# Eight places for whole weight slabs in the second layer's expert stage, in place of six

### What is the reference?

```python
def grouped_moe(h, router_w, router_b, wg, wu, wd):
    N = h.shape[0]
    scores = jax.nn.sigmoid((h @ router_w).astype(jnp.float32))
    ...
    combine = jnp.sum(jax.nn.one_hot(idx, N_EXPERTS, dtype=jnp.float32) * w[..., None], axis=1)
    y = jnp.zeros((N, h.shape[1]), jnp.float32)
    for e in range(N_EXPERTS):
        a = jax.nn.silu(h @ wg[e]) * (h @ wu[e])
        y = y + combine[:, e:e + 1] * (a @ wd[e]).astype(jnp.float32)
    return y.astype(h.dtype)
```

### What does the change do?

Two more places are made for whole slabs. The arena now holds four (from column 4608 on), `actT` one, the ring's first place one, `rows` one, and the ring's second place one. What lay there moves: an expert's small buffers (`xc`, `sgl_s`, `act_s`, `y_s`) to the first three modulation rows in `mod`, `acT` to the end of the arena, the four reloaded row tiles `xe_s` to the ring's second place. SyncE issues four slabs instead of three after the output projection's input is ready, then one after the router's last logits, one once the ring's last slab is used, one behind the row tiles, and the eighth when the row tiles have been turned and copied. A scratch output of ScalarE moves to another part of the arena.

```diff
-        wtmp, junk2 = arena[:, 0:512], arena[:, 8192:9216]
+        wtmp, junk2, junk3 = arena[:, 0:512], arena[:, 8192:9216], arena[:, 1024:2048]
...
-        xe_s = [arena[:, 4608 + D * t:4608 + D * t + D] for t in range(4)]
         flat = ring[:].rearrange("p a b -> p (a b)")
-        xc = flat[:, SLAB:SLAB + 1024].rearrange("p (b k s) -> p b k s", b=2, k=KD)
-        acT = flat[:, SLAB + 1024:SLAB + 1536].rearrange("p (b k s) -> p b k s", b=2, k=KF)
-        sgl_s, act_s = flat[:, SLAB + 2048:SLAB + 2560], flat[:, SLAB + 2560:SLAB + 3072]
-        y_s = flat[:, SLAB + 3072:SLAB + 4096].rearrange("p (b n) -> p b n", b=2)
-        whole = ([arena[:, 9216 + SLAB * i:9216 + SLAB * i + SLAB] for i in range(3)]
-                 + [actT[:].rearrange("p a b -> p (a b)"), rows[:].rearrange("p a b -> p (a b)"), flat[:, 0:SLAB]])
+        xe_s = [flat[:, SLAB + D * t:SLAB + D * t + D] for t in range(4)]
+        take = cut(mod[:].rearrange("p a b -> p (a b)"), 0)
+        xc = take(1024).rearrange("p (b k s) -> p b k s", b=2, k=KD)
+        sgl_s, act_s = take(512), take(512)
+        y_s = take(1024).rearrange("p (b n) -> p b n", b=2)
+        acT = arena[:, 20992:21504].rearrange("p (b k s) -> p b k s", b=2, k=KF)
+        whole = ([arena[:, 4608 + SLAB * i:4608 + SLAB * i + SLAB] for i in range(4)]
+                 + [actT[:].rearrange("p a b -> p (a b)"), flat[:, 0:SLAB], rows[:].rearrange("p a b -> p (a b)"), flat[:, SLAB:2 * SLAB]])
...
+        ws = [(s, 16 * NE) for s in ml] + [(S[n], 16 * NT) for n in ("xl0", "xl1")]
...
-                        sp.dma_start(whole[i % 6], src).then_inc(ml[i % 6], 16)
+                        sp.dma_start(whole[i % 8], src).then_inc(ws[i % 8][0], 16)
 
                     sp.wait_ge(S["omix"], NT + tiles_of(1))
-                    for i in range(3):
+                    for i in range(4):
                         whole_loaded(i)
                     slabs(RING_LOOP[1])
                     sp.wait_ge(S["lpt"], NT + tiles_of(1))
-                    whole_loaded(3)
+                    whole_loaded(4)
+                    sp.wait_ge(S["slab_used"], RING_LOOP[1])
+                    whole_loaded(5)
                     sp.wait_ge(S["scat"], 16 * 2 * (NT + tiles_of(1)))
                     for t in range(4):
                         sp.dma_start(xe_s[t], X_s[t * P:(t + 1) * P, :]).then_inc(es[t], 16)
-                    whole_loaded(4)
-                    sp.wait_ge(S["slab_used"], RING_LOOP[1])
-                    for i in range(5, len(SLABS)):
-                        if i >= 6:
-                            e, m = SLABS[i - 6]
-                            sp.wait_ge(S["c_dn" if m == 2 else "c_gu"], e + 1)
+                    whole_loaded(6)
+                    sp.wait_ge(S["x_tile"], sorted_tiles(0) + 4)
+                    whole_loaded(7)
+                    for i in range(8, len(SLABS)):
+                        e, m = SLABS[i - 8]
+                        sp.wait_ge(S["c_dn" if m == 2 else "c_gu"], e + 1)
                         whole_loaded(i)
...
-                        pe.wait_ge(ml[i % 6], 16 * (NE + i // 6 + 1))
-                        return whole[i % 6].rearrange("p (k n) -> p k n", k=KF if m == 2 else KD)
+                        landed_in, loads = ws[i % 8]
+                        pe.wait_ge(landed_in, loads + 16 * (i // 8 + 1))
+                        return whole[i % 8].rearrange("p (k n) -> p k n", k=KF if m == 2 else KD)
...
-                    E.step(A(junk2, x_sb[:, (i if l == 0 else 2 * i), :], ACT.Square, accum_out=ss[:, i:i + 1]), "sqs")
+                    E.step(A(junk3, x_sb[:, (i if l == 0 else 2 * i), :], ACT.Square, accum_out=ss[:, i:i + 1]), "sqs")
```

### Where does the old version spend its time?

The page is one execution under the profiler, slowest core; times in us unless marked ns, Lnnn a source line. Parts: engine busy times, 40 slices in busy tenths (PEclk is TensorE's granted clock), DMA queues, the critical chain, the costliest instruction groups (busy, mean ns, idle before and its releaser), DMA issues.

```text
span 1297.6 us, 14779 instructions
## 1 busy us (share of the span) xinstructions
PE 1084.8 (84%) x5678; PEld 737.8 (57%) x5678; DVE 684.6 (53%) x873; ACT 503.8 (39%) x648; POOL 189.6 (15%) x186
## 2 busy tenths in 40 slices
PE   4899979879988899999999668878789597888872
PEld 3688835555456788888887657754454432222320
DVE  0536297792154599999997455566943310000012
ACT  2533246630032788888885344234502110000001
POOL 0001070531003000000000202053600100000001
PEclk9899979998997999999999879889999799999996
DMA  9331335224136799999995603053555589999993
GB/s 380 151 130 66 121 155 195 99 97 194 66 148 244 272 376 415 389 410 395 397 399 233 244 21 149 33 204 130 195 194 216 238 350 427 426 428 428 426 413 114
DMA packets 39673, 323.33 MB, mean 249 GB/s; under 512 B 4768, under 2 KB 7072, under 8 KB 15792
## 3 DMA queue, kind: packets, MB, share of 16 engines
q1 hardware_dynamic: 32272, 297.14, 57.2%
q0 software_dynamic: 7328, 25.20, 5.0%
HBM read 300.28 MB, written 22.05 MB: 248 GB/s over the span
## 4 chain that ended last, share of the span: by engine, by line
PE 32%; DMA 17%; DVE 12%; issue 6%; ACT 3%; POOL 2%; SPq 0%; POOLq 0%; ACTq 0%; DVEq 0%; PEldq 0%
PE banks L1031 15%; DMA actT<-in_moe_w_up 11%; PE banks L1094 6%; DVE arena L1501 3%; PE banks L940 2%; DMA arena<-in_moe_w_down 2%; DMA ring<-in_w_in 1%; PE banks L790 1%; PE banks L788 1%; DVE arena L1703 1%; DVE w_lo L1861 1%; POOL expert_in L601 1%; PE banks L1114 1%; DMA arena<-expert_in 1%; DMA expert_out<-ring 1%
## 5 line engine op out<-in xcount | busy, mean ns | idle before, releaser
L1861 DVE TENSOR_TENSOR w_lo<-arena,w_hi 128x2048 fp32r<-128x2048 f32 x96 | 215.9, 2285 | 16.0 <-ACT w_hi L1163 15.9
L1163 ACT ACTIVATE w_hi<-arena 128x2048 fp32r<-128x2048 f32 x96 | 183.9, 1919 | 56.2 <-DMA arena<-in_moe_w_up 14.9
L1031 PE MATMUL banks<-w_hi,xs 128*128 128x512 f32 x512 | 165.5, 394 | 0.6 <-DVE xs L1867 0.6
L1094 PE MATMUL banks<-arena,ring 128*64 128x512 f32 x272 | 124.6, 649 | 13.1 <-DMA actT<-in_moe_w_up 10.5
L1163 ACT ACTIVATE arena<-banks 128x512 f32<-128x512 f32 (+3 forms) x108 | 60.2, 569 | 165.8 <-PE banks L921 28.0
L1936 DVE COPY ring<-banks 128x256 f32<-128x256 f32 x16 | 6.8, 425 | 194.3 <-PE banks L1103 194.3
L1031 PEld LDWEIGHTS banks<-w_hi,xs 128*128 128x128 f32 x512 | 96.4, 188 | 20.2 <-DVE xs L1867 0.8
L1031 PE MATMUL banks<-w_lo,xs 128*128 128x512 f32 x256 | 99.8, 390 | 0.0
L940 PE MATMUL banks<-ring,actT 128*128 128x512 f32 x192 | 85.8, 608 | 1.9 <-ACT actT L1163 1.3
L1031 PE MATMUL banks<-w_hi,acs 128*128 128x512 f32 x256 | 84.7, 398 | 2.5 <-DVE acs L1879 1.8
L1094 PE MATMUL banks<-ring 128*64 128x512 f32 x112 | 59.5, 693 | 21.8 <-DMA arena<-in_moe_w_up 21.8
(11 more groups left out here) (228 smaller groups left out, 2062.1 us busy)
## 6 DMA issues: line engine op xcount, KB each, us to landing
ring<-in_w_mod SPq DMA_DIRECT2D x20, 2048.0 KB, 7.5
arena<-in_moe_w_gate SPq DMA_DIRECT2D x32, 1024.0 KB, 7.3
arena<-in_moe_w_up SPq DMA_DIRECT2D x32, 1024.0 KB, 7.8
arena<-in_moe_w_down SPq DMA_DIRECT2D x32, 1024.0 KB, 6.6
arena<-in_moe_w_gate SPq DMA_DIRECT2D x9, 2048.0 KB, 18.5
ring<-in_w_in SPq DMA_DIRECT2D x8, 2048.0 KB, 7.2
arena<-in_moe_w_up SPq DMA_DIRECT2D x8, 2048.0 KB, 21.3
actT<-in_moe_w_up SPq DMA_DIRECT2D x8, 2048.0 KB, 23.0
```

Source lines behind the costliest of these rows:

```text
L1031: last = mm(bank, act2[:, a, ka, :], w[b][:, k, 512 * h:512 * h + 512], start=(ka == 0 and a + b == 0), stop=(ka == kk - 1 and a == 1))
L1094: last = mm(ps[e % 2][64 * m:64 * m + 64, :], xc[:, e % 2, k, :], w[m][:, k, :], start=(k == 0), stop=(k == KD - 1))
L1163: return A(o, i, ACT.Copy)
L1861: v.tensor_tensor(w_lo[:, i % 6], raw[:, i % 6, :], w_hi[:, i % 4].bitcast(f32), ALU.subtract).then_inc(S["w_rest"], 1)
```

### How fast was the old version?

| | before |
|---|---|
| median of 3 runs | 1299.35 us (1295.58 to 1304.2) |
| the profiled execution's own time | 1299.31 us |
| its span | 1297.6 us |
| TensorE busy | 84% of the span |
| VectorE busy | 53% |
| ScalarE busy | 39% |
| GpSimd busy | 15% |
| bytes moved by DMA | 323.33 MB, mean 249 GB/s |

### Did it help?

Change in run time: -0.62%.

Over 16 runs each the changed kernel takes 1296.05 us (1288.56 to 1299.81) and the kernel before 1303.11 us (1295.58 to 1307.32). The ratio is 0.9938, 95% interval 0.992 to 0.9957. That is 8.1 us of 1303.11 (1303.11 x 0.0062), between 5.6 and 10.4 us: faster, and by less than 1%. The two medians themselves lie 7.1 us apart, inside that interval. The level of before is itself 3.8 us above the three runs that were known ahead of the change.

The account below looks back on a forecast made before the run. The prediction took the weight stream to bound the second layer's expert stage. Two slabs fewer at its restart, 2 x 4.9 = 9.8 us less with the tail unchanged, gave 1289.5 us, 8 in 10 between 1285.5 and 1294.5.

Parts of the forecast that it names:

- the stage is bound by the stream: Second layer's expert stage: the weight stream sets the time, with the DMA engines wholly busy at 426 GB/s.
- 2 x 4.9 = 9.8 us: At the stream's restart, about 1048 us: 40 slabs left instead of 42, each 4.9 us, so 9.8 us less.
- The pause before the restart: Gap in DMA traffic from 1043 to 1048 us, before the second layer's expert stream restarts; it was to stay.
- The feared delay of the modulation slab and of the scatter: Before the expert stream: early slabs push both back by 4.9 us each and the 4.1 us scatter doubles, ending at 1303 us.
- TensorE's time behind the last up slab: End of the second layer's expert stage: 7.1 us of compute per up slab, and an unchanged tail behind the stream.
- the chain's pieces of 23 us: Second layer's expert stage: TensorE was said to wait about 23 us for an up slab, then compute for 7.1 us.

### Why was the prediction right about the gain and wrong about the time?

**What the change gained, and why.** The kernel is faster by 8.1 us (ratio 0.9938, interval 0.992 to 0.9957). The cause is that two more weight slabs have landed when the expert stage's weight stream restarts, so two fewer are left for the stretch in which the DMA engines are the limit. It was shown by dose, in one trace each: with neither of the two extra slabs issued ahead of the restart the last up slab lands 216.6 us after the first gate product, with one of them 211.6 us, with both 206.8 us, 4.9 us for each, which is one slab of 2.1 MB at 427 GB/s. With the eight places and the new layout kept and only the two slabs issued late, the kernel took 1.0 times the time of before (0.9983 to 1.0018).

**What was right.** The prediction said that the stage is bound by the stream, that two slabs would move in stretches where the DMA engines stood idle, that nothing behind them would be pushed back, and that this is worth 2 x 4.9 = 9.8 us. Each holds: the last up slab lands 9.9 us sooner after the first gate product (216.9 to 206.9 us), and from the output projection to the first gate product it is 76.67 us against 76.74. The pause before the restart stayed, as was said, though about 4 us long and not 5: at 1042 to 1044 us of the changed kernel 8 GB/s were moved. The feared delay of the modulation slab and of the scatter did not come; the scatter's piece of the chain is 4.08 us against 4.10.

**The term that was mis-sized: TensorE's time behind the last up slab.** The prediction took 7.1 us for every gate and up product and an unchanged end. It had read the chain's pieces of 23 us as TensorE's wait for an up slab. They are a slab's time from issue to landing; TensorE itself stands idle for only 1.7 or 3.4 us ahead of a product, and in the kernel before the chain passes over every second product, the slow ones. When TensorE waits on the stream, about every second gate and up product starts at half clock: 8.78 us instead of 7.09, with single matmuls of 1061 ns instead of 592. The slabs come every 15.3 us, so a slow product leaves a wait of 1.7 us ahead of the next, which is fast and leaves 3.4 us, and after those the next is slow again. The last steps of the changed kernel, from its timeline (start us, us, engine, line, operation, count, and in brackets the idle time before and what ended it):

```profile
1212.44 0.61 PE L1099 MATMUL banks<-rows,mod 128*64 128x512 f32 x1 [3.54 <-DMA ring<-in_moe_w_up]
...
1227.76 7.09 PE L1099 MATMUL banks<-arena,mod 128*64 128x512 f32 x32 [1.74 <-DMA arena<-in_moe_w_up]
...
1243.07 0.61 PE L1099 MATMUL banks<-actT,mod 128*64 128x512 f32 x1 [3.43 <-DMA ring<-in_moe_w_up]
```

The kernel before has this too, with a granted clock of 0.66 between 1240 and 1245 us. The first matmul of its last two gate and up products, in the same view:

```profile
1240.20 0.73 PE L1094 MATMUL banks<-ring 128*64 128x512 f32 x1 [3.44 <-DMA arena<-in_moe_w_up]
...
1255.51 0.61 PE L1094 MATMUL banks<-arena,ring 128*64 128x512 f32 x1 [1.73 <-DMA actT<-in_moe_w_up]
```

The first of the two took 8.78 us and the second 7.09; the chain names only the second. For all experts but the last it costs nothing, since the next slab isn't there yet. In the kernel before the last expert came after a wait of 1.73 us and was fast; in the changed kernel it came after 3.43 us and was slow, in both executions that were looked at. That gives back 1.7 of the 9.9 us: the stage is 8.2 us shorter, close to the 8.1 us measured over whole runs (5.6 to 10.4). With products of no use in the waits, which left TensorE idle for 1.2 to 1.4 us ahead of each product, the clock stayed at 1.00 and the last product took 7.09 us. So the clock fell because TensorE stood idle in the wait. Which experts fall on the long waits goes back to where TensorE first waits: ahead of expert 4, for 4.6 us, in the kernel before, and ahead of expert 6, for 2.1 us, in the changed one. That link was read from the traces and not tested by itself. On which of the two waits the last product falls is thus an accident of the alternation. Nor does the length of a wait settle it: with both slabs issued late the last product waited 3.44 us and still took 7.09 us, and after waits of 2.1 to 2.3 us products took 8.8 us in three traces (both slabs late, one slab late, and the trace with filled waits, ahead of the first one filled) and 7.09 us in the two of the changed kernel. What decides these cases stays open.

The Trainium skill, page "TensorE: Matmul & The Clock Gate", section "HAM oscillation — how this bites in real kernels", describes a loop whose waits for DMA let the clock fall, so that the next matmuls start at half rate. Here the trace agrees (granted clock 0.50 between 1244 and 1246 us after a wait of 3.43 us), with one difference: there every round starts slow, and here about every second one, as a slow product eats the wait behind it.

**The larger error in the time: the level it started from.** The prediction took its 9.8 us off 1299.35 us, the median of three runs, and gave 1289.5 us with 1294.5 at the upper end. Over 16 runs the kernel before takes 1303.11 us, and 3.8 of the 6.6 us between 1289.5 and the measured 1296.05 are that difference alone; 1.7 are the slow last product, and the rest, about 1 us, lies within the interval. With the right level the same sum gives 1293.3 us, and with the slow last product alone 1291.2 us; both lie within the range. Only the two together, 1295.0 us, lie outside it. The three runs had spread over 8.6 us (1295.58 to 1304.2), a sign that a median of them is known only to within some us, and the range reached no more than 5 us upwards for this and all other errors. Over 16 runs the times of the kernel before differ by 12 us. In the two executions of the changed kernel that were traced, most of such a difference arises in the first layer's expert stage, as the last section shows.

### What carries over to other kernels?

Where a stage is bound by a continuous stream, count what is left to move when the stream restarts: here each transfer placed in an earlier idle stretch was worth its full time at the stream's rate (4.9 us), and more places were worth nothing when the extra loads weren't issued in that idle time. Behind the last transfer, look at the clock at which the last product will run: here a slow start cost nothing in the middle of the stream and its full price, 1.7 us, at the end. A piece of the chain that ends in a load is not the engine's wait; the idle time in the timeline is. When the forecast of a small gain is given as a time, take the level's own spread into the range.

### What did the runs show of the hardware that was not expected?

**Two executions of one kernel differ by 12 us before the second layer's output projection.** It starts at 959.46 us in one profiled execution of the changed kernel and at 971.63 us in the other. Most of the difference arises in the first layer's expert stage: its first gate or up product starts at 430.0 and 432.0 us, its last down product at 714.7 and 726.6 us, so 9.9 us are added there. In stretches of 250 us, first the execution of 1286.9 us:

```profile
450.00:700.00 250.00, 248.72 (x1133) 205.26 (x1134) 236.06 (x145) 204.37 (x153) 7.57 (x14) 1.00 1.00 394
```

and the one of 1299.1 us:

```profile
450.00:700.00 250.00, 243.97 (x1096) 197.52 (x1095) 228.37 (x141) 198.18 (x150) 7.54 (x14) 1.00 0.99 381
```

Both show the clock at 1.00 and DMA engines that are hardly ever idle (1.00 and 0.99), yet 394 against 381 GB/s. TensorE is nearly always busy too, 248.72 of the 250 us in the one and 243.97 in the other. In the second layer's stage the rate was the same in both (425 to 429 and 426 to 429 GB/s in its full slices). What lowers the rate in the first layer only stays open. Between 550 and 600 us a share of 1.00 stands beside 403 GB/s in the execution of 1286.9 us and beside 381 GB/s in the trace with both slabs issued late. So a busy share of 1.00 doesn't say that the rate is the best one, and a difference of 10 us between two single runs of this kernel says little about the change.

**The slow start alternates.** A product at half clock shortens the wait behind it from 3.4 to 1.7 us, and after 1.7 us the next one ran at full clock in all six traces. So the pattern mostly keeps itself up with a steady stream; the exception is the fast last product after 3.44 us. The chain shows only some of the products; the pattern is seen in the timeline of TensorE, by the idle time in brackets.
